# A triangular inverse of 128, taken as two squares of 64 in two corners of the matrix array

**Profiler page.** The page is one execution under the profiler, slowest core; times in us unless marked ns, Lnnn a source line. Parts: engine busy times, 40 slices in busy tenths (PEclk is TensorE's granted clock), DMA queues, the critical chain, the costliest instruction groups (busy, mean ns, idle before and its releaser), DMA issues. The chain is left out here.

```text
span 2753.6 us, 37277 instructions
## 1 busy us (share of the span) xinstructions
PE 2534.8 (92%) x14028; PEld 1843.3 (67%) x14028; DVE 1457.9 (53%) x2690; ACT 692.0 (25%) x1306; POOL 793.1 (29%) x655
## 2 busy tenths in 40 slices
PE   8999996999798889588869997899999999999999
PEld 5555554899644444255548775687888888888887
DVE  4565644566256655133434533357877877871132
ACT  2434421232245556333321102212100000000000
POOL 0101101355133444343407312034323323311530
PEclk9999998899899999799989998999999999999999
DMA  6011013211521002777734303232111111122345
GB/s 221 26 50 51 26 50 122 77 45 55 158 75 56 23 21 66 239 266 253 246 138 157 127 16 122 92 115 68 46 46 33 45 46 38 40 84 101 145 152 91
DMA packets 205092, 263.59 MB, mean 96 GB/s; under 512 B 58673, under 2 KB 134962, under 8 KB 204530
## 3 DMA queue, kind: packets, MB, share of 16 engines
q1 hardware_dynamic: 181730, 188.33, 21.6%
q0 software_dynamic: 16928, 60.96, 6.2%
q10 hardware_dynamic: 6256, 11.93, 1.4%
HBM read 227.55 MB, written 37.81 MB: 96 GB/s over the span
## 5 line engine op out<-in xcount | busy, mean ns | idle before, releaser
L3495 PE MATMUL tr_bank<-ahead_turned,ahead_main 128*128 128x272 f32 x1056 | 249.3, 392 | 1.4 <-issue 1.4
L3556 PE MATMUL tr_bank<-tr_early,ahead_turned 128*128 128x272 f32 x1056 | 242.3, 392 | 0.0
L3495 PEld LDWEIGHTS tr_bank<-ahead_turned,ahead_main 128*128 128x128 f32 x1056 | 200.6, 190 | 43.0 <-issue 1.8
L3556 PEld LDWEIGHTS tr_bank<-tr_early,ahead_turned 128*128 128x128 f32 x1056 | 200.6, 190 | 41.4
L1105 PE MATMUL front_wide<-front_w_nat,front_x 128*128 128x512 f32 (+1 forms) x576 | 224.2, 546 | 0.0
L1105 PEld LDWEIGHTS front_wide<-front_w_nat,front_x 128*128 128x128 f32 x576 | 109.4, 190 | 107.5 <-issue 95.7
L3246 POOL TENSOR_TENSOR tr_early<-tr_early,tr_small 128x1088 f32<-128x1088 f32 x22 | 54.7, 2488 | 382.0 <-DVEq L4015 382.0
L1874 POOL TENSOR_SCALAR pa_s_win<-pa_s_win,pa_sums 128x640 f32<-128x640 f32 (+4 forms) x64 | 104.5, 1648 | 175.9 <-DVEq L1991 175.9
L1091 PE MATMUL front_acc<-front_x,front_w_c 128*128 128x364 f32 (+1 forms) x480 | 150.1, 472 | 0.0
L1091 PEld LDWEIGHTS front_acc<-front_x,front_w_c 128*128 128x128 f32 x480 | 92.3, 192 | 56.8 <-issue 3.1
L2516 PE MATMUL ns_cc<-ahead_turned,ns_wab 64*64 64x256 f32 x2048 | 120.3, 394 | 3.3 <-issue 3.0
(11 more groups left out here) (599 smaller groups left out, 5043.5 us busy)
## 6 DMA issues: line engine op xcount, KB each, us to landing
ahead_main<-in_cache_kv SPq DMA_DIRECT2D x136, 256.0 KB, 4.2
ahead_turned<-in_w_down SPq DMA_DIRECT2D x40, 704.0 KB, 4.3
ahead_main<-in_w_up SPq DMA_DIRECT2D x44, 512.0 KB, 4.7
ahead_main<-in_cache_kv POOLq DMA_DIRECT2D x80, 256.0 KB, 4.7
ns_last<-in_cache_kv POOLq DMA_DIRECT2D x40, 256.0 KB, 4.8
ahead_main<-in_cache_memT POOLq DMA_DIRECT2D x2, 4096.0 KB
tr_early<-in_cache_memV POOLq DMA_DIRECT2D x2, 4096.0 KB
front_w_c<-in_w_chan SPq DMA_DIRECT2D x12, 512.0 KB, 3.5
```

Of the source, the lines that this page charges most:

```text
L3495: mm = pe.matmul(out[:, h, :], w[:, k, :], b[:, k, cols], start=(k == 0), stop=(k == KD // 2 - 1))
L3556: mm = pe.matmul(out[:, h, :], w[:, f_, :], b[:, f_, cols], start=(f_ == 0), stop=(f_ == FH - 1))
```

**Timings so far.**

| | before |
|---|---|
| time, median of 3 runs | 2755.15 us (2751.51 to 2756.05) |
| time of the profiled execution | 2755.34 us |
| its span | 2753.6 us |
| TensorE busy (matrix passes) | 2534.8 us, 92% |
| VectorE busy | 1457.9 us, 53% |
| GpSimd busy | 793.1 us, 29% |
| ScalarE busy | 692.0 us, 25% |
| mean granted TensorE clock | 0.959 |

**Reference program.**

```python
def _gated_delta(q, k, v, beta, g, s0):
    C = GDN_CHUNK                      # 64
    gc = jnp.cumsum(chunk(g), axis=-1)
    decay = jnp.where(causal, jnp.exp(jnp.where(causal, diff, 0.0)), 0.0)
    a_mat = jnp.where(strict, jnp.einsum('bnhid,bnhjd->bnhij', kb, kc) * decay, 0.0)
    rhs = jnp.concatenate([vc * bc[..., None], kb * jnp.exp(gc)[..., None]], axis=-1)
    sol = lax.linalg.triangular_solve(jnp.eye(C, dtype=f32) + a_mat, rhs, left_side=True,
                                      lower=True, unit_diagonal=True)
    u, w = sol[..., :dv], sol[..., dv:]
    ...
    def step(S, xs):
        v_new = u_c - jnp.einsum('bhck,bhkv->bhcv', w_c, S)
        o_c = jnp.einsum('bhck,bhkv->bhcv', qd_c, S) + jnp.einsum('bhij,bhjv->bhiv', qk_c, v_new)
        S = S * jnp.exp(gl_c)[..., None, None] + jnp.einsum('bhck,bhcv->bhkv', kd_c, v_new)
        return S, o_c
```

**Change tried.** The inverse no longer works on 128x128 tiles whose corners are zero for levels 1 to 5, but on two squares of 64 for each head: rows 0 to 63 and rows 64 to 127 of tiles half as wide. Each square has its own corner of the 128x128 array (rows LO to columns LO, rows HI to columns HI). `Y` is made from the whole matrix and masked by VectorE as it leaves the bank. `X` is no longer corrected by a product of its own, but is the transpose of `Z`, made by a product with the identity into the bank of `Z` and taken out by ScalarE. GpSimd makes the first masked part alone. ScalarE copies the two squares into a full tile (`full`), whose corners VectorE clears once at the start, and puts level 6 in its corner.

```diff
-        level = st.sb("level", [P, 6, P])
+        level = st.sb("level", [P, 7, P // 2])
...
-        tm = several("tm", 2)
-        X = several("X", 2)
-        Z = several("Z", 2)
-        Y = several("Y", 2)
+        tm = several("tm", 2, (P, H, P // 2))
+        X = several("X", 2, (P, H, P // 2))
+        Z = several("Z", 2, (P, H, P // 2))
+        Y = several("Y", 2, (P, H, P // 2))
+        full = several("full", 2)
...
+                def per_square(out, lhs, rhs):
+                    for h in range(H):
+                        for r in (LO, HI):
+                            mm = pe.matmul(out[r, sq(h)], lhs(r, h), rhs(r, h), start=True, stop=True)
+                    return mm
+
+                def turn_squares(out, src):
+                    for h in range(H):
+                        for r in (LO, HI):
+                            mm = pe.matmul(out[r, sq(h)], src[r, h, :], ident[r, r], start=True, stop=True)
+                    return mm
+
                 def first(t):
...
-                    for h in range(H):
-                        mm = pe.transpose(a_bank[s][:, hd(h)], tm[s][:, h, :], ident[:, :])
-                    mm.then_inc(y_done[s], 1)
+                    turn_squares(a_bank[s], tm[s]).then_inc(y_done[s], 1)
 
                 def y_product(t, l):
                     s = slot(t)
                     pe.wait_ge(z_ready[s], z_at(t, l - 1))
+                    if l == 6:
+                        for h in range(H):
+                            mm = pe.matmul(a_bank[s][LO, sq(h)], bm_of(t)[HI, h, LO], Z[s][HI, h, :], start=True, stop=True)
+                        mm.then_inc(y_done[s], 1)
+                    else:
+                        per_square(a_bank[s], lambda r, h: bm_of(t)[r, h, r], lambda r, h: Z[s][r, h, :]).then_inc(y_done[s], 1)
+                    if l > 1:
+                        turn_squares(z_bank[s], Z[s]).then_inc(x_done[s], 1)
+
+                def z_product(t, l):
+                    s = slot(t)
+                    pe.wait_ge(y_ready[s], e_at(t, l))
...
                         pe.wait_ge(x_ready[s], x_at(t, l - 1))
...
-                    pe.wait_ge(tm_ready[s], z_at(t, l))
-                    per_head(a_bank[s], lambda h: tm[s][:, h, :], lambda h: Z[s][:, h, :]).then_inc(y_done[s], 1)
-
-                def zx_products(t, l):
...
-                    per_head(z_bank[s], lambda h: X[s][:, h, :], lambda h: Y[s][:, h, :]).then_inc(z_done[s], 1)
-                    if l == 5:
...
-                    elif l < last_level(t):
-                        per_head(a_bank[s], lambda h: Y[s][:, h, :], lambda h: X[s][:, h, :]).then_inc(x_done[s], 1)
+                    else:
+                        per_square(z_bank[s], lambda r, h: X[s][r, h, :], lambda r, h: Y[s][r, h, :]).then_inc(z_done[s], 1)
...
+                def take_x(t, l):
+                    s = slot(t)
+                    act.wait_ge(x_done[s], x_at(t, l))
+                    act.activation(X[s][:, :, :], squares_of(z_bank[s]), ACT.Copy).then_inc(x_ready[s], 1)
+
+                def assemble(t):
+                    s = slot(t)
+                    act.wait_ge(z_ready[s], z_at(t, 2 if t == SAMPLE else 5))
+                    act.activation(full[s][LO, :, LO], Z[s][LO, :, :], ACT.Copy)
+                    a = act.activation(full[s][HI, :, HI], Z[s][HI, :, :], ACT.Copy)
...
                     for l in range(1, N):
-                        take_y(a, l)
-                        take_y(b, l)
+                        if l > 1:
+                            take_x(a, l - 1)
+                            take_x(b, l - 1)
+                        if l == 6:
+                            take_corner(a)
+                            take_corner(b)
+                            assemble(a)
+                            assemble(b)
...
-                def part(t, l):
+                def part(t):
...
+                    for r in (LO, HI):
+                        pool.drain()
+                        q = pool.tensor_tensor(tm[s][r, :, :], bm_of(t)[r, :, r], over_heads(level[:, 0, :])[r], ALU.mult)
+                    q.then_inc(tm_ready[s], 1)
+                    pool.drain()
...
                     for l in range(1, 6):
-                        part(a, l)
-                        part(b, l)
...
-                        dve.tensor_tensor(flat(Z[s]), flat(Z[s]), z_bank[s][:, :], ALU.subtract).then_inc(z_ready[s], 1)
-
-                def take_x(t, l):
+                        dve.tensor_tensor(Z[s][:, :, :], Z[s][:, :, :], squares_of(z_bank[s]), ALU.subtract).then_inc(z_ready[s], 1)
+
+                def take_y(t, l):
                     s = slot(t)
...
+                    dve.wait_ge(y_done[s], y_at(t, l))
+                    dve.tensor_tensor(Y[s][:, :, :], squares_of(a_bank[s]), over_heads(level[:, l, :]), ALU.mult).then_inc(y_ready[s], 1)
...
+                        take_y(a, l)
+                        take_y(b, l)
                         take_z(a, l)
-                        take_x(a, l)
                         take_z(b, l)
-                        take_x(b, l)
```

More of the change, by code:

```diff
@@ L141, in stage_delta @@
         col_ready = st.sem("col_ready")
+        cleared = st.sem("cleared")
         ring_done = st.sem("ring_done")
@@ L257, in heads_of, with squares_of, sq, over_heads @@
             return b[r, :].rearrange("p (h n) -> p h n", h=H)
+        def squares_of(b, r=slice(0, P)):
+            return b[r, 0:2 * P].rearrange("p (h n) -> p h n", h=H)
+        def sq(h):
+            return slice(h * P // 2, (h + 1) * P // 2)
+        def over_heads(ap):
+            return ap.unsqueeze(1).to_broadcast([P, H, P // 2])
         with nc.Block() as block:
@@ L328, in turn @@
                     mm.then_inc(ring_done, 1)
+                def per_square(out, lhs, rhs):
[8 more added lines that the diff above has]
+                    return mm
                 def first(t):
                     s = slot(t)
-                    pe.wait_ge(tm_ready[s], z_at(t, 0))
+                    pe.wait_ge(tm_ready[s], nth(t) + 1)
                     if nth(t):
                         pe.wait_ge(w_ready[s], nth(t))
-                    for h in range(H):
-                        mm = pe.transpose(a_bank[s][:, hd(h)], tm[s][:, h, :], ident[:, :])
-                    mm.then_inc(y_done[s], 1)
+                    turn_squares(a_bank[s], tm[s]).then_inc(y_done[s], 1)
                 def y_product(t, l):
@@ L341, in y_product @@
                     pe.wait_ge(z_ready[s], z_at(t, l - 1))
+                    if l == 6:
[9 more added lines that the diff above has]
+                    pe.wait_ge(y_ready[s], e_at(t, l))
                     if l == 1:
                         pe.wait_ge(x0_ready[s], nth(t) + 1)
+                        if nth(t):
+                            pe.wait_ge(u_ready[s], nth(t))
                     else:
@@ L347, in y_product @@
                         for h in range(H):
-                            mm = pe.matmul(a_bank[s][LO, h * P + 64:(h + 1) * P], bm_of(t)[HI, h, LO], Z[s][HI, h, HI], start=True, stop=True)
-                        mm.then_inc(y_done[s], 1)
-                        return
-                    pe.wait_ge(tm_ready[s], z_at(t, l))
-                    per_head(a_bank[s], lambda h: tm[s][:, h, :], lambda h: Z[s][:, h, :]).then_inc(y_done[s], 1)
-                def zx_products(t, l):
[L355 to L361, removed]
-                        mm.then_inc(z_done[s], 1)
-                        return
-                    per_head(z_bank[s], lambda h: X[s][:, h, :], lambda h: Y[s][:, h, :]).then_inc(z_done[s], 1)
-                    if l == 5:
-                        for h in range(H):
-                            mm = pe.matmul(a_bank[s][LO, h * P:h * P + 64], Y[s][LO, h, LO], X[s][LO, h, LO], start=True, stop=True)
-                        mm.then_inc(x_done[s], 1)
-                    elif l < last_level(t):
-                        per_head(a_bank[s], lambda h: Y[s][:, h, :], lambda h: X[s][:, h, :]).then_inc(x_done[s], 1)
@@ L372, in solve @@
+                            mm = pe.matmul(z_bank[s][LO, sq(h)], X[s][LO, h, :], Y[s][LO, h, :], start=True, stop=True)
+                        mm.then_inc(z_done[s], 1)
+                    else:
+                        per_square(z_bank[s], lambda r, h: X[s][r, h, :], lambda r, h: Y[s][r, h, :]).then_inc(z_done[s], 1)
                 def solve(t):
                     s = slot(t)
[L374 to L377, removed]
+                    pe.wait_ge(full_ready[s], nth(t) + 1)
@@ L378, in solve @@
                     pe.wait_ge(ring_free, fill_at["kt", t] + 1)
-                    per_head(a_bank[s], lambda h: wr[s][:, h, :], lambda h: Z[s][:, h, :]).then_inc(w_done[s], 1)
+                    per_head(a_bank[s], lambda h: wr[s][:, h, :], lambda h: full[s][:, h, :]).then_inc(w_done[s], 1)
                     pe.wait_ge(ring_free, fill_at["vt", t] + 1)
```

(70 more changed lines are left out.)

**Estimate beforehand.** The prediction took TensorE to bind in the delta stage's pairs of tiles. Four pairs at -5.2 us make -21 us and the sample tile gives 2 more: 2733 us, within 2713 to 2761 us.

**Effect.** The edit saved 0.9% of the run time.

The kernel took 2728.6 us (median of 4 runs, 2725.06 to 2730.83) where the kernel before took 2754.2 us (4 runs, 2751.51 to 2756.05): 25.6 us less, a ratio of 0.991 with a 95% interval of 0.9898 to 0.9922. The profiled execution of the changed kernel has a span of 2729.2 us.

What follows compares the result with a forecast made beforehand.

Steps and rivals of the forecast that it cites:

- The price of a pass: Square products of the inverse, delta stage: 40 ns a pass, 544 passes in 21.8 us, 8.7 us less for a pair.
- The row from another stage that it leaned on: Passes of 256 columns on alternated corners, 59 ns each, against 236 ns for 272 columns on the whole array.
- the 18.5 us of the other products: Third pair, delta stage: the 170 of TensorE's 450 passes outside the inverse, at 109 ns each, which stay.
- The waits: Each pair: VectorE's argument blocks ahead of the first product's mask, and ScalarE's four copies before the corner; 3.5 us charged.
- the 5.2 us that were forecast for every pair: Delta stage: what each of four pairs of tiles gains after the charged waits, together -21 us.
- The first pair: First of the delta stage's four pairs of tiles, forecast to gain 5.2 us like the others.
- sample tile: Delta stage: the sample tile waits for two masks less, which gives 2 us more.
- The other side: Corners don't overlap, a pass stays at 61 ns, +6 us for each of four pairs, 2779 us; slower 0.13.

**Why the prediction was right.**

**The main cause.** Two squares in two corners overlap on TensorE, and a square product costs about half of a full one: where the two corners alternate, sixteen passes take 0.47 us, and a product of four heads on the whole array, eight passes, takes 0.89 us (both from start to start). So the passes of the third pair cover 37.95 us where they covered 48.10, and the pair is 6.7 us shorter. Before the change they covered the whole pair, so what was taken off the other engines can hardly have shortened it. The cause is shown from the other side too. With the order alone changed, so that neighbouring passes share a corner, the 32 passes that open a pair take 1.46 instead of 1.08 us, the last three pairs lose 14.2 of the 23.2 us that they had gained, and the kernel goes from 2728.6 to 2750.2 us, where it can't be told from the kernel before (ratio 0.9998, 0.998 to 1.0016). The 9.0 us that the three pairs keep there are not divided: the corners still overlap in part, and the halved evictions of VectorE and the masks that GpSimd no longer writes are in that run too. A first pair 4.8 us longer than before, with the clock at 0.78, takes back half of them. The Trainium skill, "TensorEngine Tiling (Array Packing)", section "Key Properties", says that tiles of the array load weights and multiply in parallel; the traces agree, 29 ns a pass in two corners against about 61 in one.

**The price of a pass.** The prediction took 40 ns for a pass, between the 61 ns of one corner and half of that. It is 29 ns from start to start, so half was the better reading. The row from another stage that it leaned on, 59 ns for a pass of 256 columns, comes from a loop that goes round all four corners (by that stage's code): it bore out that corners overlap, but not by how much two of them do. On the pair the price of a pass comes out nearer to the forecast: the records cover 37.95 us of the third pair, and less the 18.5 us of the other products 19.4 us are left for the inverse, where 21.8 were forecast. The prediction had no term for what lies between 544 x 0.029 = 15.8 us and 19.4: the ends of groups, the changes between corners and whole array told of below, and the last product of level 6, whose sixteen passes stand in one corner and take 1.07 us. Their shares weren't worked out.

**The waits.** 3.5 us for a pair were charged, for VectorE's arguments (the blocks that prepare the next pair's decays) ahead of the mask and ScalarE's copies before the corner. In the third pair no pass runs in 3.45 us, and moving the arguments behind the masks took it from 41.4 to 38.8 us. There the term was right in kind and in size, and mostly VectorE's; ScalarE's copies weren't tried by themselves. As one size for every pair it was not: no pass runs in 5.69 us of the second pair and in 0.34 us of the last. The last has no arguments to make, and there almost nothing is given back: 34.5 us for 44.5, twice the 5.2 us that were forecast for every pair.

**The first pair.** This is the term that went wrong. It was to gain 5.2 us like the others, and lost 4.1 us in the first profile of the change. Its granted clock stood at 0.50, the lower level of 1.2 GHz, for most of the stretch from 540 to 562 us, where the kernel before had 1.00. In the changed kernel TensorE had stood still for VectorE's mask, 2.43 us until 522.7 and 1.75 us until 540.6, before the falls at 524 and 541 us; before the change it was busy in 66.03 of the pair's 66.6 us and kept the clock from 515 us on. The same instructions took 70.7, 62.95 and 60.0 us in three profiles, at mean clocks of 0.73, 0.84 and 0.89, so the pair gains 6.6 us where the clock holds best, and loses 4.1 where it stays low longest. The Trainium skill, "TensorE: Matmul & The Clock Gate", section "What's actually happening", describes the clock as throttled by default and released by activity. That fits the two kernels. In the five profiles of the changed kernel and its variants TensorE waits 1.75 to 2.43 us for the mask thirteen times between 515 and 580 us; at eleven of these waits the clock falls, at two it holds (2.43 and 2.23 us), and no other fall begins in that stretch. The kernel before has no such wait there and no fall. So the change brings the waits, and the falls go with them; that the waits alone cause them, and what sets how long a fall lasts, is not shown. With 80 passes put into the pair one of the two waits and its fall were gone, but the passes cost their 8.7 us.

**The sum.** The windows give 1.6 (sample tile) - 4.1 + 6.5 + 6.7 + 10.0 = 20.7 us in the first profile of the change, and the stage's end 20.8. A second profile of the change ended the stage at 691.03 us, 28.8 us before the kernel before. What follows the stage took 2030.1 and 2029.3 us in the two profiles of the change and 2033.8 and 2030.7 us in those of the kernel before, a spread that is not told apart from the change. Forecast were 22 us and measured 25.6: a pass that was cheaper, a last pair without waits, and a first pair that gave some of it back. That the two lie so near is partly luck. The last three pairs gave 23.2 us, where three times 5.2 makes 15.6, and the first pair, which lost 4.1 us instead of gaining 5.2, took more than that surplus back; in the first profiles the stretch behind the stage, for which nothing was forecast, then gave 3.6 us.

**The other side.** The way to a slower kernel was that the corners don't overlap, at 2779 us. Taking part of the overlap away, by the order of the passes alone, brought the kernel to 2750 us, about the time of before: the condition was the right one. Without any overlap it wasn't tried: in that order too, the next product's passes in the other corner run beside those of the last.

**What to carry to other kernels.**

A block-diagonal product of two halves pays in full on TensorE only if passes for different corners alternate: with four heads of one corner in a row, three pairs kept 9.0 of the 23.2 us that they gained here, and the kernel none that could be measured. Price a pass from start to start, and put the corner in the inner loop. Once the matrix engine takes less, look at what stands ahead of the evictions on the engine that drains the banks; moving two blocks of VectorE behind them was worth 2.6 of 41.4 us here. A stage in which TensorE used to be busy throughout may lose its clock once it has gaps (0.73 for 0.90 in the first pair), so compare the granted clock of a stretch before its times.

**What was not expected of the hardware.**

Passes of different corners don't keep the order of the program in the records: with four heads of one corner in a row, passes of the next product (580.07, 580.13 us) start between those of the product ahead of it (580.02, 580.12 us). A pass took 36 to 46 ns there instead of 61.

A change between corners and the whole array costs about 0.1 us each way. In the changed kernel three whole-array products between square ones start at 624.43, 625.43 and 626.32 us and the next square one at 627.31: 1.00, 0.89 and 0.99 us, where eight such passes take 0.89 us from start to start among their own kind. A single one between two square ones takes 1.09 us (641.30 to 642.39). The Trainium skill, "TensorEngine Tiling (Array Packing)", section "Key Properties", says that changing the tiling mode drains TensorE; the 0.1 us fit that, though no record shows the draining itself.
